# The last norm of a hybrid decoder trunk: weight first, turn to tokens, scale per token on the way out

## The chip, the cores and the metric

The kernel runs on one core of one Trainium2 chip. The metric is the time of one execution on the device in microseconds; the number that counts is the median of several plain runs. A profile was taken in a further execution of its own.

## The reference

`x` has 512 tokens of 1024 features, in float32. Two layers follow each other; each adds a mixer (attention heads and mLSTM heads) and then a convolutional feed-forward network to `x`. What the change touches is the very end:

```
def rms_norm(x, g):
    y = x * lax.rsqrt(jnp.mean(x * x, axis=-1, keepdims=True) + RMS_EPS)
    return y * g
...
        x = x + g2 * conv_ffn(h, ...)        # last layer, last term
    return rms_norm(x, final_g)              # (1, 512, 1024) float32
```

Each token's row of 1024 features is divided by the root of its mean square, and each feature is multiplied by its weight `final_g`. The output has 2,097,152 bytes.

## The kernel before

The residual `xT` lies in SBUF turned round: feature on the partition, token along the row, as eight chunks (`c8`, KD = 8) of 128 features by 512 tokens. `T` is 512, `P` 128, `TT` = 4 tiles of 128 tokens, `L` = 2 layers. The program is written by hand as one stream of instructions per engine, kept in step by semaphores; each `wait_ge` holds the whole engine. The order in a stream is the order of execution.

Weights come in units. SP loads a unit into a ring, ScalarE rounds it into a high part (`high`), GpSimd subtracts to get the low part (`low`), and TensorE makes three passes for each product (`three`, lines 1531 to 1533). The down projection of the feed-forward network is units 40 to 51 of a layer: four pairs of output chunks (q = 0 to 3) of three units each. When a pair is complete in two PSUM banks, VectorE adds it to `xT` (`x_update`, line 1037) and raises `s_xu`. Pair q lies in banks (2, 3), (4, 5), (0, 1), (2, 3). Chunk 7 is added in two halves.

The last unit (`last_unit`) does the first output chunk of its pair, then the second, with two of the three sums of squares put between its products (`sum_squares`, line 1511). GpSimd squares and adds chunks 0 to 5 (`hm` buffer 2), ScalarE squares 6 and 7 (`last_squares`, lines 704 and 711). After the last product TensorE waits for chunk 5's update, runs four filler matmuls (`keep_clock`, line 1526), the last sum of squares for chunk 7, three fillers, and then `spread` (line 1520). The sum lands with a token on each partition in bank 7, columns 0 to 3.

From there the end before goes as follows.

- ScalarE: `norm_root`, the root (line 735).
- VectorE: `rstd`, the reciprocal into `ms` (993) and four diagonal matrices from it (996).
- TensorE: `spread` multiplies ones with the diagonals, so that bank 7 has each token's factor along the row on every partition.
- VectorE: for each chunk, `xT` times final_g times bank 7 into one of three `hm` buffers (1464, `s_fin`).
- TensorE: four transposes of 128x128 for each chunk into bank `c8 % 4` (1983, `s_yT`).
- ScalarE: a copy of the bank to `otok`, which has tokens on the partitions (941, `s_yev`).
- SP: a store for each chunk (523). It holds 128 columns of all 512 tokens: 512 pieces of 512 bytes. At the end SP waits until all eight have landed.

Shapes that come back below: the mixer turns its result with the same kind of transposes (line 1903), the start of the kernel turns `x` (1486), SP's loads of `x` are 128 rows of 4 KB each (392), the loads of `ada_w` and of the first `w_in` units have rows of 2 KB (397, 407), and those of `ffn_down` rows of 1 KB (407).

Of the kernel before, what the change touches and what calls it, by code (L numbers as in the profile page):

```python
# [38 lines left out]
ALU = mybir.AluOpType  # L39
# [3 lines left out]
P = 128  # L43
# [74 lines left out]
def build(nc, x, c, positions, norm1_g, norm2_g, ada_w, ada_b, w_in, cmp_pos, cmp_w1, cmp_w2,  # L118
# [3 lines left out]
    with ctx:  # L122
# [22 lines left out]
        sqb = place("sqb", [P, R, DH], at=cursor[0] + 4 * 4 * T)  # L145
        late_craw = place("late_craw", [P, 2, T], at=cursor[0] + 2 * 4 * T)
        pickw = place("pickw", [P, MH, P], F32R, at=cursor[0] + 5 * 4 * T)
        h_lo = place("h_lo", [P, KD, T], F32R)
        raw_at = cursor[0]
        w_raw = place("w_raw", [P, RAW, SLOT])  # L150
# [122 lines left out]
        def sem(name):  # L273
            return ctx.enter_context(nc.semaphore(name))
# [41 lines left out]
        s_xu = sem("s_xu")  # L316
        s_y1, s_y2, s_z, s_fv, s_fhi, s_flo = (sem(n) for n in (
            "s_y1", "s_y2", "s_z", "s_fv", "s_fhi", "s_flo"))
        s_fin, s_yT, s_yev = sem("s_fin"), sem("s_yT"), sem("s_yev")

        block = ctx.enter_context(nc.Block())

# [1 line left out]
        def pair(i):  # L324
            return bank[2 * i], bank[2 * i + 1]
# [18 lines left out]
        def mix_pair(z):  # L344

            return pair(3 if z == 0 else (1, 0, 2)[(z - 1) % 3])

        def unit_used(eng, l, u):

# [40 lines left out]
        def _(sp):  # L390
# [127 lines left out]
                    load(l, u, load_cols(l, u, ffn_down, (d // 3) * 256, *DOWN_K[d % 3]))  # L518
                    beside(KF + d)

            for c8 in range(KD):
                sp.wait_ge(s_yev, c8 + 1)
                sp.dma_start(out[0].rearrange("(t p) n -> p t n", p=P)[:, :, c8 * P:(c8 + 1) * P],
                             otok[:, :, c8 * P:(c8 + 1) * P]).then_inc(s_out, 16)
            sp.wait_ge(s_out, 16 * KD)


        @block.gpsimd
# [148 lines left out]
        def _(act):  # L677
# [258 lines left out]
                sqrt_table()  # L936
                last_squares(2 * KD + 2 * KD * l, 2 * l + 2, AUNITS if l == 0 else None)
            norm_root(2 * L)
            for c8 in range(KD):
                act.wait_ge(s_yT, c8 + 1)  # L940
                s.activation(otok[:, :, c8 * P:(c8 + 1) * P],
                             bank[c8 % 4].rearrange("p (t n) -> p t n", t=TT), ACT.Copy).then_inc(s_yev, 1)


        @block.vector
        def _(dve):
# [51 lines left out]
            def norm(l, n, chunks, which):  # L998
# [7 lines left out]
                for c8 in range(KD + 1):  # L1006
# [6 lines left out]
                    if c8 >= 1:  # L1013
# [4 lines left out]
                                               in1=h_hi[:, b, :].bitcast(F32),  # L1018
                                               op0=ALU.add, op1=ALU.subtract).then_inc(s_hlo, 1)

            def x_update(l, gate, before=None):

                for q in range(4):
                    if before is not None:
                        before(q)
                    if q == 3:
                        dve.wait_ge(s_half, 2 * l + (1 if gate == 16 else 2))
                    else:
                        unit_used(dve, l, U_OUT + q if gate == 16 else U_DOWN + 3 * q + 2)
                    for e in range(2):  # L1030
                        c8 = 2 * q + e
                        if c8 == KD - 1:
                            unit_used(dve, l, U_OUT + 3 if gate == 16 else UNITS - 1)
                        ps = (pair((q + 2) % 3) if gate == 16 else pair((q + 1) % 3))[e]
                        for a in range(2 if c8 == KD - 1 else 1):
                            part = slice(a * T // 2, (a + 1) * T // 2) if c8 == KD - 1 else slice(0, T)
                            last = v.scalar_tensor_tensor(out=xT[:, c8, part], in0=ps[:, part],  # L1037
                                                          scalar=mod[:, gate + c8:gate + c8 + 1],
                                                          in1=xT[:, c8, part], op0=ALU.mult, op1=ALU.add)
                            if c8 == KD - 1 and a == 0:  # L1040
                                last.then_inc(s_xh, 1)
                        last.then_inc(s_xu, 1)

            def early(j):

# [410 lines left out]

                x_update(l, 40, before_down if l == 0 else None)

            rstd(2 * L)
            dve.wait_ge(s_rb, 2 * L + 1)  # L1460
            for c8 in range(KD):
                if c8 >= 3:
                    dve.wait_ge(s_yT, c8 - 2)
                v.scalar_tensor_tensor(out=hm[:, c8 % 3, :], in0=xT[:, c8, :],
                                       scalar=par_all[:, FROW // P, FROW % P + c8:FROW % P + c8 + 1], in1=bank[7],
                                       op0=ALU.mult, op1=ALU.mult).then_inc(s_fin, 1)


        @block.tensor
        def _(pe):  # L1470
# [110 lines left out]
            def column_unit(u, banks, nk, rhs, first, last, ready=None, between=None):  # L1581

                for kk in range(nk):
# [9 lines left out]
                    if between is not None:  # L1593
                        between(kk)

            def last_unit(u, banks, nk, rhs, first, n, spare):

                for e in range(2):
# [7 lines left out]
                        ins = three(banks[e], w_hi[:, u % HI, at:at + P], w_lo[:, slot_of(l, u), at:at + P], hi, lo,  # L1606
                                    first and kk == 0, kk == nk - 1)
                    ins.then_inc(s_used if e else s_half, 1)
                pe.wait_ge(s_xu, KD * n + 6)
                keep_clock(4, spare)  # L1610
                sum_squares(n, (2,))
                keep_clock(3, spare)
                spread(n)
                if n < 2 * L:
                    keep_clock(6, spare)

            def h_of(k):
# [17 lines left out]
            for l in range(L):  # L1635
# [319 lines left out]
                for d in range(UNITS - U_DOWN):  # L1955
# [19 lines left out]
                    else:  # L1975
                        column_unit(u, pair((q + 1) % 3), k1 - k0, hidden, d % 3 == 0, d % 3 == 2,
                                    made if q == 0 else None)
            for c8 in range(KD):
                pe.wait_ge(s_fin, c8 + 1)
                if c8 >= 4:  # L1980
                    pe.wait_ge(s_yev, c8 - 3)
                for t in range(TT):
                    last = nc.tensor.transpose(bank[c8 % 4][:, t * P:(t + 1) * P],
                                               hm[:, c8 % 3, t * P:(t + 1) * P], ident[:])
                last.then_inc(s_yT, 1)


NAMES = ["x", "c", "positions", "norm1_g", "norm2_g", "ada_w", "ada_b", "w_in", "cmp_pos", "cmp_w1", "cmp_w2",
# [18 lines left out]
```

## Time and profile before

| | us |
|---|---|
| median of 3 plain runs | 1494.6 |
| lowest, highest | 1493.36, 1495.09 |
| the profiled execution | 1491.63 |
| its span (first to last recorded instruction) | 1489.5 |
| TensorE busy | 1437.8 |
| VectorE, ScalarE, GpSimd busy | 607.5, 514.6, 648.5 |
| mean granted clock of TensorE | 0.991 |

The times of rows in a trace count from the start of the span. Engines are PE (TensorE, with PEld for its weight loads), DVE (VectorE), ACT (ScalarE), POOL (GpSimd) and SP, which issues DMAs (SPq). A number in brackets with an arrow says how long the engine was idle before, and who ended that. The granted clock is a share of full speed. The DMA share is the mean busy share of the core's 16 DMA engines, and GB/s is what they moved.

### The profile page before, as it was taken

How to read it: one execution, taken by the hardware profiler on the slowest of the kernel's cores; microseconds unless marked ns; L12 is line 12 of the kernel's file. 1: busy time of each engine (PE TensorE's matmuls, PEld its weight loads, DVE VectorE, ACT ScalarE, POOL GpSimd, SP SyncE). 2: the span in 40 equal slices, each digit the busy share in tenths (PEclk: the TensorE clock that was granted, in tenths of full speed). 3: DMA queues.
4: the chain of work that ended last, by engine and by line, in shares of the span. 5: the costliest groups of instructions: out<-in, count | busy, mean ns of one | idle time of the engine just before them, and what ended most of it. 6: DMA issues, size and time to landing. Idle time of an engine off the chain costs nothing.

```text
span 1489.5 us, 17761 instructions
## 1 busy us (share of the span) xinstructions
PE 1437.8 (97%) x7194; PEld 1186.1 (80%) x7194; DVE 607.5 (41%) x1047; ACT 514.6 (35%) x683; POOL 648.5 (44%) x298
## 2 busy tenths in 40 slices
PE   5799999989999999999999999999999999999998
PEld 5688887877788888888877888787778888888886
DVE  5726356758454444442130563684433121211002
ACT  4312344552333333321132243445424333332112
POOL 0434225233454555444643432343264455554461
PEclk8899999999999999999999999999999999999999
DMA  9632110044266665654332321100022332323221
GB/s 366 193 100 87 57 57 29 1 141 170 80 177 184 195 185 174 193 193 164 124 114 60 114 86 57 57 1 1 29 86 85 91 108 85 113 85 102 90 91 57
DMA packets 185045, 163.19 MB, mean 110 GB/s; under 512 B 16037, under 2 KB 151685, under 8 KB 184965
## 3 DMA queue, kind: packets, MB, share of 16 engines
q1 hardware_dynamic: 183796, 161.83, 34.4%
q8 instruction: 56, 0.92, 0.2%
q10 hardware_dynamic: 1169, 0.25, 0.1%
q14 instruction: 24, 0.20, 0.0%
HBM read 159.96 MB, written 2.10 MB: 109 GB/s over the span
## 4 chain that ended last, share of the span: by engine, by line
PE 81%; issue 6%; DVE 4%; POOL 3%; ACT 3%; POOLq 2%; DMA 1%; DVEq 0%; ACTq 0%; SPq 0%
PE psum L1531 19%; PE psum L1533 18%; PE psum L1532 18%; PE psum L1563 4%; PE psum L1564 4%; PE psum L1566 3%; PE psum L1835 2%; POOL w_lo L555 2%; ACT w_hi L722 1%; PE psum L1572 1%; PE psum L1679 1%; PE psum L1700 1%; PE psum L1497 1%; DVE psum L1052 1%; PE psum L1511 1%
## 5 line engine op out<-in xcount | busy, mean ns | idle before, releaser
L555 POOL TENSOR_TENSOR w_lo<-w_raw,w_hi 128x2048 fp32r<-128x2048 f32 x76 | 350.9, 4617 | 473.4 <-ACT w_hi L722 472.5
L722 ACT ACTIVATE w_hi<-w_raw 128x2048 fp32r<-128x2048 f32 (+2 forms) x104 | 192.9, 1854 | 618.0 <-PE psum L1533 484.4
L1531 PE MATMUL psum<-h_hi,w_hi 128*128 128x512 f32 x928 | 367.1, 396 | 3.1 <-POOL w_lo L555 2.2
L1533 PE MATMUL psum<-h_hi,w_lo 128*128 128x512 f32 x928 | 361.7, 390 | 0.0
L1532 PE MATMUL psum<-h_lo,w_hi 128*128 128x512 f32 x928 | 361.3, 389 | 0.0
L1531 PEld LDWEIGHTS psum<-h_hi,w_hi 128*128 128x128 f32 x928 | 174.4, 188 | 39.6 <-POOL w_lo L555 3.1
L1533 PEld LDWEIGHTS psum<-h_hi,w_lo 128*128 128x128 f32 x928 | 174.2, 188 | 36.9
L1532 PEld LDWEIGHTS psum<-h_lo,w_hi 128*128 128x128 f32 x928 | 174.4, 188 | 34.7
L560 POOL TENSOR_TENSOR w_lo<-w_raw,w_hi 128x1792 fp32r<-128x1792 f32 (+2 forms) x28 | 112.3, 4012 | 143.7 <-ACT w_hi L722 143.7
L1431 DVE SCALAR_TENSOR_TENSOR fy<-psum,par,fy 128x511 f32<-128x511 f32 x44 | 33.0, 750 | 277.9 <-ACT fy L922 277.9
L1531 PE MATMUL psum<-hid_hi,w_hi 128*128 128x512 f32 x352 | 137.9, 392 | 0.0
L1533 PE MATMUL psum<-hid_hi,w_lo 128*128 128x512 f32 x352 | 137.1, 389 | 0.0
L1532 PE MATMUL psum<-hid_lo,w_hi 128*128 128x512 f32 x352 | 137.0, 389 | 0.0
L1563 PE MATMUL psum<-w_hi,h_hi 128*128 128x512 f32 (+1 forms) x320 | 121.7, 380 | 5.7 <-ACT h_hi L745 2.6
L1564 PE MATMUL psum<-w_lo,h_hi 128*128 128x512 f32 (+1 forms) x320 | 119.5, 373 | 0.0
L1037 DVE SCALAR_TENSOR_TENSOR xT<-psum,mod,xT 128x512 f32<-128x512 f32 (+1 forms) x36 | 23.4, 688 | 216.6 <-PE psum L1533 216.3
L1566 PE MATMUL psum<-w_hi,h_lo 128*128 128x512 f32 (+1 forms) x256 | 93.9, 367 | 0.0
L1084 DVE SCALAR_TENSOR_TENSOR psum<-a_raw,cact,psum 128x512 f32<-128x512 f32 x96 | 72.4, 754 | 38.4 <-DMA a_raw<-in_ada_w 31.3
L1835 PE MATMUL psum<-v_sw,pt 128*128 128x65 f32 x640 | 78.6, 276 | 1.9 <-ACT pt L863 1.0
L1835 PEld LDWEIGHTS psum<-v_sw,pt 128*128 128x128 f32 x640 | 75.0, 192 | 6.0 <-issue 4.0
L1533 PEld LDWEIGHTS psum<-hid_hi,w_lo 128*128 128x128 f32 x352 | 66.1, 188 | 13.9
L1531 PEld LDWEIGHTS psum<-hid_hi,w_hi 128*128 128x128 f32 x352 | 66.1, 188 | 13.5
(264 smaller groups left out, 1908.9 us busy)
## 6 DMA issues: line engine op xcount, KB each, us to landing
w_raw<-in_ffn_up SPq DMA_DIRECT2D x88, 512.0 KB, 4.9
a_raw<-in_ada_w SPq DMA_DIRECT2D x56, 512.0 KB, 4.5
w_raw<-in_w_in SPq DMA_DIRECT2D x48, 512.0 KB, 4.5
w_raw<-in_ffn_down SPq DMA_DIRECT2D x32, 512.0 KB, 4.4
w_raw<-in_w_out SPq DMA_DIRECT2D x16, 512.0 KB, 4.3
a_raw<-in_ada_w SPq DMA_DIRECT2D x6, 1024.0 KB, 6.6
a_tok<-in_ada_w SPq DMA_DIRECT2D x6, 1024.0 KB, 7.1
w_raw<-in_ffn_down SPq DMA_DIRECT2D x16, 384.0 KB, 3.0
```

Source lines behind the costliest of these rows:

```text
L555: g.tensor_tensor(w_lo[:, slot_of(l, u), :], w_raw[:, slot_of(l, u), :], w_hi[:, u % HI, :].bitcast(F32), ALU.subtract).then_inc(s_lo, 1)
L560: g.tensor_tensor(w_lo[:, slot_of(l, u), 0:n], w_raw[:, slot_of(l, u), 0:n], w_hi[:, u % HI, 0:n].bitcast(F32), ALU.subtract).then_inc(s_l ...
L722: s.activation(w_hi[:, u % HI, 0:n], w_raw[:, r, 0:n], ACT.Copy).then_inc(s_hi, 1)
L1084: last = v.scalar_tensor_tensor(out=acc if k < KD - 1 else asum[:, g % 2, :], in0=cols[:, kk, :], scalar=cact[:, k:k + 1], in1=acc, op0=AL ...
L1431: v.scalar_tensor_tensor(out=y[:, 1:T], in0=a_ps[:, 0:T - 1], scalar=par[:, FW + KF + f:FW + KF + f + 1], in1=y[:, 1:T], op0=ALU.mult, op1 ...
L1531: m(ps, l_hi, r_hi, start=first, stop=False)
L1532: m(ps, l_hi, r_lo, start=False, stop=False)
L1533: return m(ps, l_lo, r_hi, start=False, stop=last)
L1563: m(ps, h_hi[:, k, tile], hi, start=k == 0, stop=False)
L1564: m(ps, h_hi[:, k, tile], w_lo[:, slot_of(l, u), kk * n:(kk + 1) * n], start=False, stop=False)
L1566: last = m(ps, h_lo[:, k, tile], hi, start=False, stop=k == KD - 1)
L1835: last = m(bank[4 + br][:, h * (DH + 1):(h + 1) * (DH + 1)], pt[:, z % 2, br, h * P:(h + 1) * P], v_sw[:, kb, br, gr, :], start=(kb == 0 a ...
```

## The change

The multiply by `final_g` moves into `x_update` of the last layer. After each pair's update, VectorE drains and writes two chunks of a new tile `fin` = `xT` times the weight. `fin` takes the place of `h_lo`, which is not read any more by then. TensorE turns `fin` to tokens without the per-token factor: `tokens(0)`, for features 0 to 511, right after the last product and ahead of the last sum of squares, and `tokens(1)`, for features 512 to 1023, behind it. A bank (`Y_BANK`) now holds one tile of 128 tokens by 512 features. The fillers, the diagonals and `spread` are left out for this norm. ScalarE copies token tiles 0 and 2 out of PSUM, VectorE 1 and 3, each with the factor `ms[:, t]` as scale, after VectorE's reciprocal (`s_ms`). SP issues eight stores again, each of one token tile by 512 features: 128 pieces of 2048 bytes.

```diff
+        fin = place("fin", [P, KD, T], at=cursor[0])
         h_lo = place("h_lo", [P, KD, T], F32R)
...
+        Y_BANK = ((0, 1, 4, 5), (6, 2, 3, 0))
...
-            for c8 in range(KD):
-                sp.wait_ge(s_yev, c8 + 1)
-                sp.dma_start(out[0].rearrange("(t p) n -> p t n", p=P)[:, :, c8 * P:(c8 + 1) * P],
-                             otok[:, :, c8 * P:(c8 + 1) * P]).then_inc(s_out, 16)
+            for half in range(2):
+                for t in range(TT):
+                    sp.wait_ge(s_yV if t % 2 else s_yA, 2 * half + t // 2 + 1)
+                    cols = slice(half * T, (half + 1) * T)
+                    sp.dma_start(out[0, t * P:(t + 1) * P, cols], otok[:, t, cols]).then_inc(s_out, 16)
...
-            for c8 in range(KD):
-                act.wait_ge(s_yT, c8 + 1)
-                s.activation(otok[:, :, c8 * P:(c8 + 1) * P],
-                             bank[c8 % 4].rearrange("p (t n) -> p t n", t=TT), ACT.Copy).then_inc(s_yev, 1)
+            act.wait_ge(s_ms, 1)
+            for half in range(2):
+                for t in (0, 2):
+                    act.wait_ge(s_yT, half * TT + t + 1)
+                    s.activation(otok[:, t, half * T:(half + 1) * T], bank[Y_BANK[half][t]], ACT.Copy,
+                                 scale=ms[:, t:t + 1]).then_inc(s_yA, 1)
...
+            def finish(c8):
+                return v.tensor_scalar(fin[:, c8, :], xT[:, c8, :],
+                                       par_all[:, FROW // P, FROW % P + c8:FROW % P + c8 + 1], None, ALU.mult)
...
+                    if l == L - 1 and gate == 40:
+                        dve.drain()
+                        for c8 in (2 * q, 2 * q + 1):
+                            finish(c8).then_inc(s_fin, 1)
...
-            rstd(2 * L)
-            dve.wait_ge(s_rb, 2 * L + 1)
-            for c8 in range(KD):
...
+            dve.wait_ge(s_rt, 2 * L + 1)
+            v.reciprocal(ms[:], root[:])
+            dve.drain().then_inc(s_ms, 1)
+            for half in range(2):
+                for t in (1, 3):
+                    dve.wait_ge(s_yT, half * TT + t + 1)
+                    v.tensor_scalar(otok[:, t, half * T:(half + 1) * T], bank[Y_BANK[half][t]], ms[:, t:t + 1],
+                                    None, ALU.mult).then_inc(s_yV, 1)
...
+            def tokens(half):
+                pe.wait_ge(s_fin, 6 if half == 0 else KD)
+                for t in range(TT):
+                    if half and t == TT - 1:
+                        pe.wait_ge(s_yA, 1)
+                    for i in range(4):
+                        last = nc.tensor.transpose(bank[Y_BANK[half][t]][:, i * P:(i + 1) * P],
+                                                   fin[:, half * 4 + i, t * P:(t + 1) * P], ident[:])
+                    last.then_inc(s_yT, 1)
...
-                pe.wait_ge(s_xu, KD * n + 6)
-                keep_clock(4, spare)
-                sum_squares(n, (2,))
-                keep_clock(3, spare)
-                spread(n)
-                if n < 2 * L:
+                if n == 2 * L:
+                    tokens(0)
+                    sum_squares(n, (2,))
+                    tokens(1)
+                else:
+                    pe.wait_ge(s_xu, KD * n + 6)
+                    keep_clock(4, spare)
+                    sum_squares(n, (2,))
+                    keep_clock(3, spare)
+                    spread(n)
                     keep_clock(6, spare)
```

The eight chunks of transposes at the end of TensorE's stream are taken out with their waits.

## Rows read from the trace of the kernel before

**Rows 1.** The page: span, and busy time of each engine.

```profile
span 1489.5 us, 17761 instructions
PE 1437.8 (97%) x7194; PEld 1186.1 (80%) x7194; DVE 607.5 (41%) x1047; ACT 514.6 (35%) x683; POOL 648.5 (44%) x298
```

**Rows 2.** Timeline 1466 to 1495: start, length, engine, line, operation, count [idle before].

```profile
1473.59 0.39 PE L1533 MATMUL psum<-hid_hi,w_lo 128*128 128x512 f32 x1
...
1474.01 0.88 DVE L1037 SCALAR_TENSOR_TENSOR xT<-psum,mod,xT 128x256 f32<-128x256 f32 x2 [5.84 <-PE psum L1533]
...
1474.53 0.81 ACT L711 ACTIVATE hm<-xT 128x256 f32<-128x256 f32 x2 [5.69 <-DVE xT L1037]
...
1475.00 1.05 PE L1511 MATMUL psum<-ones,hm 128*128 128x1 f32 x8
...
1476.09 0.26 ACT L735 ACTIVATE root<-psum,eps 128x4 f32<-128x4 f32 x1 [0.75 <-PE psum L1511]
...
1476.38 0.18 DVE L993 RECIPROCAL ms<-root 128x4 f32<-128x4 f32 x1 [1.50 <-ACT root L735]
...
1476.64 0.87 DVE L996 TENSOR_SCALAR diag<-ident,ms 128x128 f32<-128x128 f32 x4
...
1478.18 5.36 DVE L1464 SCALAR_TENSOR_TENSOR hm<-xT,par_all,psum 128x512 f32<-128x512 f32 x8 [0.66 <-PE psum L1520]
...
1479.67 5.20 ACT L941 ACTIVATE otok<-psum 128x512 f32<-128x512 f32 x8 [3.32 <-PE psum L1983]
```

**Rows 3.** Stretches: length, PE, PEld, DVE, ACT, POOL busy, granted clock, DMA share, GB/s.

```profile
1481.00:1482.00 1.00, 1.00 (x8) 0.76 (x8) 1.00 (x2) 0.94 (x2) 0.00 (x0) 1.00 0.73 214
1482.00:1483.00 1.00, 1.00 (x8) 0.52 (x7) 1.00 (x3) 0.88 (x3) 0.00 (x0) 1.00 0.96 288
...
1487.00:1488.00 1.00, 0.00 (x0) 0.00 (x0) 0.00 (x0) 0.00 (x0) 0.00 (x0) 0.50 0.94 291
1488.00:1489.00 1.00, 0.00 (x0) 0.00 (x0) 0.00 (x0) 0.00 (x0) 0.00 (x0) 0.50 0.53 169
```

**Rows 4.** Timelines of VectorE, GpSimd and ScalarE ahead of the end.

```profile
1442.26 1.41 DVE L1037 SCALAR_TENSOR_TENSOR xT<-psum,mod,xT 128x512 f32<-128x512 f32 x2 [28.51 <-PE psum L1533]
...
1444.10 4.06 POOL L560 TENSOR_TENSOR w_lo<-w_raw,w_hi 128x1792 fp32r<-128x1792 f32 x1 [4.72 <-ACT w_hi L722]
...
1453.20 1.70 ACT L722 ACTIVATE w_hi<-w_raw 128x1792 fp32r<-128x1792 f32 x1 [9.18 <-PE psum L1533]
```

**Rows 5.** Timeline rows of TensorE, then groups by line (count, busy us, mean ns).

```profile
330.22 1.91 PE L1903 MATMUL psum<-ident,mixt 128*128 128x128 f32 x16
...
14.14 5.05 PE L1486 MATMUL psum<-ident,xtok 128*128 128x128 f32 x24
...
1469.94 0.95 PE L1511 MATMUL psum<-ones,hm 128*128 128x1 f32 x8
...
L1082 DVE TENSOR_SCALAR psum<-a_raw,cact 128x512 f32<-128x512 f32 x16 | 12.1, 754 | 3.3 <-issue 2.8 <-DMA a_raw<-in_ada_w 0.5
...
L875 ACT ACTIVATE h_hi<-psum,par 128x512 fp32r<-128x512 f32 x16 | 9.7, 688 | 7.6 <-PE psum L1903 7.6
```

**Rows 6.** Timeline of SP's queue: how long issues take.

```profile
0.80 1.81 SPq L392 DMA_DIRECT2D xtok<-in_x  x4
...
1480.30 0.39 SPq L523 DMA_DIRECT2D out<-otok  x1
```

**Rows 7.** Stretches in which loads run, columns as in rows 3.

```profile
3.00:4.00 1.00, 0.00 (x0) 0.00 (x0) 0.00 (x0) 0.00 (x0) 0.32 (x2) 1.00 0.99 299
...
8.00:9.00 1.00, 0.00 (x0) 0.00 (x0) 0.00 (x0) 0.00 (x0) 0.00 (x0) 1.00 1.00 381
...
24.00:25.00 1.00, 1.00 (x11) 1.00 (x11) 0.86 (x2) 0.00 (x0) 0.00 (x0) 1.00 1.08 418
...
1444.50:1445.00 0.50, 0.50 (x3) 0.39 (x3) 0.00 (x0) 0.00 (x0) 0.50 (x1) 1.00 1.01 342
...
1445.50:1446.00 0.50, 0.50 (x4) 0.42 (x3) 0.00 (x0) 0.00 (x0) 0.50 (x1) 1.00 1.06 375
```

More of the change, by code:

```diff
@@ L318, in build @@
             "s_y1", "s_y2", "s_z", "s_fv", "s_fhi", "s_flo"))
-        s_fin, s_yT, s_yev = sem("s_fin"), sem("s_yT"), sem("s_yev")
+        s_fin, s_yT, s_yA, s_yV = sem("s_fin"), sem("s_yT"), sem("s_yA"), sem("s_yV")
+        s_ms = sem("s_ms")
         block = ctx.enter_context(nc.Block())
@@ L519, in _ @@
                     beside(KF + d)
-            for c8 in range(KD):
-                sp.wait_ge(s_yev, c8 + 1)
-                sp.dma_start(out[0].rearrange("(t p) n -> p t n", p=P)[:, :, c8 * P:(c8 + 1) * P],
-                             otok[:, :, c8 * P:(c8 + 1) * P]).then_inc(s_out, 16)
-            sp.wait_ge(s_out, 16 * KD)
+            for half in range(2):
[3 more added lines that the diff above has]
+                    sp.dma_start(out[0, t * P:(t + 1) * P, cols], otok[:, t, cols]).then_inc(s_out, 16)
+            sp.wait_ge(s_out, 16 * 2 * TT)
         @block.gpsimd
@@ L1457, in _ @@
                 x_update(l, 40, before_down if l == 0 else None)
-            rstd(2 * L)
-            dve.wait_ge(s_rb, 2 * L + 1)
-            for c8 in range(KD):
[L1462 to L1466, printed above, removed]
+            dve.wait_ge(s_rt, 2 * L + 1)
[6 more added lines that the diff above has]
+                                    None, ALU.mult).then_inc(s_yV, 1)
         @block.tensor
@@ L1977, in _ @@
                                     made if q == 0 else None)
[L1978 to L1985, printed above, removed]
 NAMES = ["x", "c", "positions", "norm1_g", "norm2_g", "ada_w", "ada_b", "w_in", "cmp_pos", "cmp_w1", "cmp_w2",
```

## The prediction

> **What bounds the kernel now.** I read the page first: TensorE is busy 97% of a span of 1489.5 us [rows 1]. The change touches only the end, so next comes the timeline of the last 24 us [rows 2]. The last matmul of the last projection starts at 1473.59. What follows is a relay: VectorE adds it to the residual (1474.01), ScalarE squares (1474.53), TensorE sums (1475.00), ScalarE takes the root (1476.09), VectorE inverts it (1476.38) and makes diagonals (1476.64), TensorE spreads them, VectorE multiplies eight chunks (1478.18, 5.36 us), TensorE turns them, ScalarE copies them out, and the first store is issued at 1480.30 [rows 6]. ScalarE's last copy ends at 1479.67 + 5.20 = 1484.87, yet the span ends 4.6 us later. The reader should see there that compute does not set the end.
>
> The table of 1 us stretches says what does [rows 3]. The DMA engines carry 214 GB/s in 1481 to 1482, then about 285 in each of six stretches (the first, 288 at a share of 0.96, and the last, 291 at 0.94, are shown), and 169 in 1488 to 1489. At 285 the first stretch is filled for 0.75 us and the last for 0.58: data runs from 1481.25 to 1488.58. GB/s times us gives KB, and the eight stretches add up to the 2.1 MB of the output, so the queue never lacks work once it starts. Hence the end is
>
> first issue 1480.30 + 0.95 to the first byte + 7.33 of data + 0.92 after the last byte = 1489.5.
>
> A change here gains by what it takes off the first store's start and by what it adds to the rate. Shorter copies behind the first store are worth nothing.
>
> **The change, part by part.**
>
> 1. *Eight extra multiplies by the norm's weight (finish), six of them early.* They follow the residual update of their pair, on a VectorE that waits over 20 us before the next pair (28.51 us idle before the third pair [rows 4]). I price one at 0.70 to 0.75 us, from that pair's updates (1.41 for two) [rows 4] and a tensor_scalar of 128x512 [rows 5]; the lower side would be a 128x128, 0.87/4 = 0.22 us [rows 2]. The third pair is at 1443.7 to 1445.2, beside GpSimd's subtraction from 1444.10 to 1448.16 [rows 4]. If the two slow each other fully, that subtraction ends 1.5 us later; TensorE frees the next weight buffer only at 1453.20, when it passes to the next unit, so 5 us cover it. Cost 0. Chunks 6 and 7 come after the last update (ends 1474.89): 1474.95 to 1476.4. VectorE is next wanted for the reciprocal, later than that (below). Cost 0; without that cover it would be at most 0.5 us.
>
> 2. *The first 16 transposes ahead of the last sum of squares.* They replace four filler matmuls, and wait for nothing: their six semaphore counts are there since 1445, and only the first four chunks are used. They start at 1473.82, when the last matmul has issued. Sixteen such transposes span 1.91 us in the mixer, the last one modelled 0.27 long, so one per (1.91 - 0.27)/15 = 0.11 us [rows 5]: the sum of squares can start at 1473.82 + 16 x 0.11 = 1475.58. The squares are ready at 1474.53 + 0.81 = 1475.34. The sum's eight passes took 0.95 us where nothing held them up [rows 5], so it ends at 1476.53 instead of 1475.00 + 1.05 = 1476.05: **0.48 us later**. This is the one thing queued behind the moved work that the end waits for. Upper bound: the 24 transposes at the start of the kernel took 5.05 us, 0.21 each [rows 5], which would make it 2.1 us later. Lower bound: the sum cannot start before 1475.34, 0.24 us later. I take 0.48, as the mixer's row has the same granted clock, shapes and neighbours.
>
> 3. *Root and reciprocal.* Root 0.26, a hop of 0.04 on each side, reciprocal 0.18, drain and hop 0.1: from 1476.53 the scale is ready at 1477.13.
>
> 4. *Gone: diagonals, spreading, the multiply, and the turn of the first chunk.* Before, the first copy by ScalarE started at 1479.67. Now it starts at 1477.13 on a bank long full. A ScalarE copy out of PSUM that takes its scale from SBUF costs 0.69 [rows 5], so the first is out at 1477.82 and the first store is issued at 1477.84: **2.46 us earlier**. The second comes from VectorE, 0.70 to 0.75, at 1477.88.
>
> 5. *Second half.* TensorE begins its 16 transposes at about 1476.45 (chunks 6 and 7 are ready at 1476.4). The last four wait for ScalarE's first copy, 1477.82, when the first twelve have just issued (1476.45 + 12 x 0.11 = 1477.77); all are done by 1478.5. ScalarE's four copies end 1477.8, 1478.5, 1479.2, 1479.9; VectorE's 1477.9, 1478.6, 1479.3, 1480.1. Each bank is full before its engine comes to it.
>
> 6. *Issues.* SP's first issue of a 256 KB store took 0.39, four loads of 128 rows took 1.81, 0.45 each [rows 6]. A store now has 128 rows where it had 512. Eight at 0.39 to 0.45 are issued by 1480.9 to 1481.4; that is 256 KB per 0.45 us, above 580 GB/s, so the queue stays supplied. Even at 0.65, the pace of ScalarE's copies before (5.20/8 [rows 2]), it would be 400 GB/s. Cost 0.
>
> 7. *The rate.* No store of 2 KB rows is in this trace. Rows from both sides: stores of 512 B rows ran at 285 GB/s [rows 3]; loads of 1 KB rows at 342 to 375 in four half-microsecond stretches (two shown), mean 360, share 1.03; loads of 2 KB rows at 381 (share 1.00) to 418 (1.08) [rows 7]. Time of one row on one of 16 engines, share counted in: 1 KB 16 x 1024 x 1.03 / 360 = 46.9 ns, 2 KB 16 x 2048 x 1.00 / 381 = 86.0 and with 1.08 / 418 84.7, mean 85.3 ns. That is 38.4 ns per KB and 8.5 ns per row. For 512 B the line gives 27.7 ns, and the stores show 16 x 512 x 0.96 / 285 = 27.6. Stores therefore lie on the loads' line, and 2 KB stores should need 85.3 ns a row: 369 GB/s at the stores' share of 0.96, 410 at the loads' best. I take the middle, 390: 2097 KB / 390 = **5.4 us instead of 7.33**. Ends: 285 (7.33 us) and 418 (5.0 us). One row speaks for the low end: the loads of x, with 4 KB rows, show 299 GB/s at share 0.99 in their first full microsecond [rows 7], though small transfers of another queue ran beside them.
>
> The Trainium skill, DMA: Bandwidth & Descriptors, section "Why small descriptors are slow", puts some 3 cycles on each packet beside its 32-byte beats. An estimate by that page is 19 beats' time for 16 at 512 B and 67 for 64 at 2 KB, 13% more rate, 323 GB/s, 6.5 us, span 1486.2. The measured step from 1 KB to 2 KB loads (360 to 400, the middle of the two rows, 11%) is larger than the page's 4.5%, so I let the measured line decide.
>
> **The sum**: 1477.84 + 0.95 + 5.4 + 0.92 = 1485.1, 4.4 us under 1489.5: 2.5 from the earlier start, 1.9 from the rate. The profiled execution took 1491.63, 2.13 beyond its span; with 4.4 less it is 1487.2. The median of the plain runs is 1494.6, 2.97 above the profiled one, and I carry the difference over: **1490.2 us**, 0.29% faster.
>
> **The rivals.**
>
> *A. The stores stay at about 285 GB/s.* What limits is then the path to HBM and not the row length. For: every full stretch of stores is at a share of about 0.95 and none rises above 291, and the 299 of x. Against: the common line of point 7. End 1477.84 + 0.95 + 7.33 + 0.92 = 1487.0, a gain of 2.5: 1492.1, 0.17%, within 0.2%.
> The Trainium skill, same page, section "Specifications", has 512 B as the least transfer for line rate; by that rule the longer rows would buy nothing and A is what comes. The trace disagrees in so far as its 2 KB loads run at 381 to 418 beside 285.
>
> *B. The transposes hold the root up.* The sum waits behind them at the slow pace, 0.21 us each: sum 2.1 us later instead of 0.48, end 1486.7, gain 2.8: 1491.8. For: the row of the kernel's start. Against: the granted clock is still 1.00 at 1482 to 1483, after the spread and most transposes [rows 3], and the mixer's row, in which the same transposes came after dense matmuls.
>
> *C. Slower than before: 128-row stores use the engines badly.* Each store now gives one engine eight rows instead of 32; if part of the engines gets none, or each idles between stores, the rate falls. The end comes later than before from 1489.5 - 1478.79 - 0.92 = 9.8 us of data on, that is below 214 GB/s. With half of the engines at the loads' 418/16 = 26.1 GB/s it is 209 GB/s, 10.0 us, end 1489.7: 1494.8, and a step further (164 GB/s, 12.8 us) is over 0.2% slower. For: nothing but that such a store isn't in the trace. Against: loads of x cut into 128 rows ran at share 0.99.
>
> *D. Another wait, or something late in the second half*, costing 0.5 to 1.5 us of the forecast at full rate: 1490.7 to 1491.7.
>
> **How the numbers follow.** Forecast 0.56 (1489.4 to 1491.0 with its terms' bounds and the runs' scatter); A 0.20, B 0.05, C 0.05, D 0.14. 0.2% is 3.0 us, about what a measurement of this kernel can tell from no change. Faster by more: the forecast's 0.56 almost whole, most of D, part of B: 0.66. Slower by over 0.2%: a part of C, and scatter: 0.04. The rest, 0.30, within. The runs of before lay 1.7 us apart, so the range goes from 1488.6, the 418 GB/s end with scatter, to 1493.3, past A's 1492.1 by as much.
>
> **What would show it.** First transposes from about 1473.8, the last sum of squares at about 1475.6, root at 1476.6. ScalarE's and VectorE's first copies at about 1477.1, first issue at 1477.8, first bytes at 1478.8. Stretches at 369 to 410 GB/s tell the rate right; 285 tells A; a sum of squares after 1476.5 tells B; a DMA share well under 0.9 between the first and last byte tells C. Last byte at 1484.2. The forecast is wrong if the span shrinks by under 3 us; above all point 7 carries it.

## The result, and the profile after

Plain runs of the changed kernel have a median of 1488.05 us (8 runs, 1486.93 to 1493.59), those of the kernel before, taken beside them and earlier, 1493.38 us (8 runs, 1491.94 to 1495.09). The ratio is 0.9967, with a 95% interval of 0.9956 to 0.9979: 0.33% faster. Measured once more (e5, below), it is 0.9974 (0.9961 to 0.9987). The forecast was 1490.2, 0.29% faster, with a range of 1488.6 to 1493.3. The direction of the gain came as forecast, and its size nearly so; the time itself lies 0.55 us below the range.

The profiled execution of the changed kernel took 1490.55 us, with a span of 1488.8. That is only 0.7 us less span than before, although the plain runs differ by about 5. So the first thing to compare is not the span but the stretch that was changed. This is the end in the timeline (start, length, engine, line, operation, count, idle time before):

```profile
1477.36 0.39 PE L1549 MATMUL psum<-hid_hi,w_lo 128*128 128x512 f32 x1
...
1477.59 1.91 PE L1619 MATMUL psum<-ident,fin 128*128 128x128 f32 x16
1477.79 0.88 DVE L1049 SCALAR_TENSOR_TENSOR xT<-psum,mod,xT 128x256 f32<-128x256 f32 x2 [5.85 <-PE psum L1549]
1478.31 0.81 ACT L716 ACTIVATE hm<-xT 128x256 f32<-128x256 f32 x2 [5.70 <-DVE xT L1049]
1478.76 0.88 DVE L1030 TENSOR_SCALAR fin<-xT,par_all 128x512 f32<-128x512 f32 x2
...
1479.33 0.95 PE L1527 MATMUL psum<-ones,hm 128*128 128x1 f32 x8
...
1480.32 0.26 ACT L740 ACTIVATE root<-psum,eps 128x4 f32<-128x4 f32 x1 [1.20 <-PE psum L1527]
1480.62 0.18 DVE L1476 RECIPROCAL ms<-root 128x4 f32<-128x4 f32 x1 [0.98 <-ACT root L740]
1480.86 2.42 ACT L948 ACTIVATE otok<-psum,ms 128x512 f32<-128x512 f32 x4 [0.28 <-DVEq L1477]
1480.92 2.73 DVE L1481 TENSOR_SCALAR otok<-psum,ms 128x512 f32<-128x512 f32 x4
1481.58 4.49 SPq L529 DMA_DIRECT2D out<-otok  x8
```

The last matmul of the last product starts at 1477.36. In the trace of before it started at 1473.59 [rows 2], 3.77 us earlier. From there to the end of the span it is 1488.8 - 1477.36 = **11.44 us**, where it was 1489.5 - 1473.59 = **15.91**. The changed part gained 4.47 us, and the traced execution had lost 3.77 of them before it came there. Sixteen transposes now stand ahead of the sum of squares, the root follows 2.96 us after the last matmul (before 2.50), the copies start 3.5 after it, and the first store is issued 4.22 after it, where it was 6.71.

The stretches of 1 us from the first byte on (length, busy times, granted clock, DMA share, GB/s; compare [rows 3]):

```profile
1482.00:1483.00 1.00, 0.26 (x3) 0.02 (x1) 1.00 (x3) 1.00 (x3) 0.00 (x0) 1.00 0.55 209
1483.00:1484.00 1.00, 0.00 (x0) 0.00 (x0) 0.64 (x1) 0.28 (x1) 0.00 (x0) 1.00 1.03 385
...
1486.00:1487.00 1.00, 0.00 (x0) 0.00 (x0) 0.00 (x0) 0.00 (x0) 0.00 (x0) 0.50 1.02 387
1487.00:1488.00 1.00, 0.00 (x0) 0.00 (x0) 0.00 (x0) 0.00 (x0) 0.00 (x0) 0.50 0.93 356
```

The full stretches carry 379 to 387 GB/s, where they carried about 285 (288 and 291 in [rows 3]). At 383, their mean, the first stretch is filled for 0.55 us and the last for 0.93: data runs from 1482.45 to 1487.93, 5.48 us.

Where the other 3.77 us went is seen 650 us earlier. TensorE waits 1.61 us for ScalarE in the second layer's projection, in the changed kernel up to 800.27, and some 1.8 us later its matmuls take 0.63 us in place of 0.39. Timeline rows and stretches of the changed kernel:

```profile
800.27 0.50 PE L1579 MATMUL psum<-w_hi,h_hi 128*128 128x512 f32 x1 [1.61 <-ACT tok L823]
...
801.52 0.39 PE L1580 MATMUL psum<-w_lo,h_hi 128*128 128x512 f32 x1
801.75 0.56 PE L1582 MATMUL psum<-w_hi,h_lo 128*128 128x512 f32 x1
802.11 0.63 PE L1579 MATMUL psum<-w_hi,h_hi 128*128 128x512 f32 x1
...
803.00:804.00 1.00, 1.00 (x4) 0.80 (x3) 0.00 (x0) 0.00 (x0) 0.95 (x1) 0.50 0.00 0
...
1039.00:1040.00 1.00, 1.00 (x4) 0.33 (x3) 0.00 (x0) 0.00 (x0) 1.00 (x1) 0.50 0.00 0
```

The same place in the trace of the kernel before, whose instructions are the same there:

```profile
799.71 0.50 PE L1563 MATMUL psum<-w_hi,h_hi 128*128 128x512 f32 x1 [1.61 <-ACT tok L818]
...
803.00:804.00 1.00, 1.00 (x6) 0.81 (x5) 0.00 (x0) 0.00 (x0) 0.42 (x1) 1.00 0.00 0
```

The idle time is 1.61 us in both. In one execution the granted clock then falls to 0.50 (1.2 of 2.4 GHz) from 801.8 to 805.2, in the other it stays. Lining up the VectorE instructions of both traces gives the price: the changed kernel's trace is 0.55 us late up to 800, 2.14 behind this stretch, and 3.77 behind a second one from 1037.3 to 1040.8. Each costs 1.6 us. The 0.55 comes from the start: the clock is low in both from about 26 us on, before up to 49.5 and in the changed kernel up to 50.9.

### The profile page after: what moved, and what is told of

Its sections match the earlier page's. It is cut to its first block, busy times and chain, and to the rows that moved or that the text cites. A ratio compares the mean times of both kernels' runs of the same rounds, so it can differ in the third digit from the quotient of the medians.

```text
span 1488.8 us, 17728 instructions
## 1 busy us (share of the span) xinstructions
PE 1434.8 (96%) x7179; PEld 1184.6 (80%) x7179; DVE 618.9 (42%) x1047; ACT 512.3 (34%) x679; POOL 649.0 (44%) x298
## 4 chain that ended last, share of the span: by engine, by line
PE 81%; issue 6%; DVE 4%; ACT 3%; POOL 3%; POOLq 2%; DMA 1%; DVEq 0%; ACTq 0%; SPq 0%
PE psum L1547 19%; PE psum L1549 18%; PE psum L1548 18%; PE psum L1579 4%; PE psum L1580 4%; PE psum L1582 3%; PE psum L1866 2%; POOL w_lo L560 2%; ACT w_hi L727 1%; PE psum L1588 1%; PE psum L1710 1%; PE psum L1731 1%; PE psum L1513 1%; DVE psum L1068 1%; PE psum L1527 1%
## 5 line engine op out<-in xcount | busy, mean ns | idle before, releaser
L1548 PEld LDWEIGHTS psum<-hid_lo,w_hi 128*128 128x128 f32 x352 | 66.1, 188 | 13.5
```

What stands on the lines that cost most here:

```text
L1548: m(ps, l_hi, r_lo, start=False, stop=False)
```

## The experiments

Tails are counted from the start of the last product's last matmul to the end of the span, so that nothing ahead of them enters. The ratio is estimated from single runs, those of a kernel against those of before taken beside them (35 for e1 to e4, 24 for e5 to e7, 17 for e8 and e9), and need not be the quotient of two medians of the table.

| kernel | last matmul | span | tail | fastest run | median (runs) | ratio to before (95%) |
|---|---|---|---|---|---|---|
| before | 1473.59 | 1489.5 | 15.91 | 1491.36 | 1493.37 (35) | |
| e1 before again | 1475.02 | 1490.9 | 15.88 | 1491.40 | 1493.00 (12) | 0.9993 (0.9981 to 1.0005) |
| e3 wide stores only | 1474.56 | 1490.5 | 15.94 | 1491.81 | 1493.23 (12) | 0.9999 (0.9985 to 1.0013) |
| e2 rows of 512 bytes | 1474.09 | 1487.2 | 13.11 | 1488.45 | 1491.93 (12) | 0.9978 (0.9966 to 0.9990) |
| changed | 1477.36 | 1488.8 | 11.44 | 1486.93 | 1488.05 (8) | 0.9967 (0.9956 to 0.9979) |
| e5 changed again | 1473.72 | 1485.2 | 11.48 | 1486.92 | 1490.24 (12) | 0.9974 (0.9961 to 0.9987) |
| e4 sum first | 1480.36 | 1491.4 | 11.04 | 1486.50 | 1489.60 (12) | 0.9964 (0.9951 to 0.9978) |
| e6 new tail | 1477.65 | 1488.4 | 10.75 | 1486.59 | 1488.72 (12) | 0.9964 (0.9951 to 0.9977) |
| e9 new tail again | 1479.99 | 1490.8 | 10.81 | 1486.37 | 1487.62 (12) | 0.9965 (0.9953 to 0.9977) |
| e7 fillers | 1474.92 | 1485.7 | 10.78 | 1487.98 | 1488.25 (7) | 0.9964 (0.9950 to 0.9978) |
| e8 fillers placed | 1474.51 | 1485.3 | 10.79 | 1487.03 | 1487.47 (5) | 0.9955 (0.9940 to 0.9971) |

**e1: the kernel before, as a control.** No edit.

> The kernel before, unchanged, as a control for the level. Theory 1 (the tail gave what was summed; the level of a run is set by how many short stretches at the lower TensorE clock it has): no difference from before, ratio 1.000 within 0.1%, single runs scatter over 2 to 4 us, and the difference between two traces lies in stretches of some 4 us at a granted clock of 0.50. From the last product's last matmul to the end of the span 15.9 us again, whatever the span. Theory 2 (the change also made the part ahead of the tail, or what lies outside the span, shorter): the time outside the span of this kernel is 2.1 us in each run, against 1.75 in the changed kernel's runs; under theory 1 alone it would be the same 1.75.

Measured: no difference, ratio 0.9993, and the tail is 15.88. Single runs of before scatter more than expected, from 1491.36 to 1498.83, 7.5 us. This trace has no stretch at the lower clock behind 60 us either, yet its last matmul starts 1.43 us later than the first trace's: the low stretch at the start lasts to 52.4 us where it lasted to 49.5. Outside the span the runs of this kernel spend 1.7 to 2.7 us, median 1.86; the 35 runs of before have a median of 1.81 and a mean of 1.94, the changed kernel's eight a median of 1.75. The 2.13 of the first profiled execution was one draw. Theory 2 loses most of its ground there, not all: 16 of the 35 lie above 1.85 us, and none of the changed kernel's above 1.80 (nor of e5's twelve). That is worth 0.2 us in the mean at most; why is open, as e4's and e7's runs, of changed kernels too, go up to 2.5 and 3.0.

**e2: the changed kernel, stores in pieces of 512 bytes.**

```diff
-        otok = place("otok", [P, TT, D], at=mixt_at)
+        otok = place("otok", [P, TT, 8, P + 8], at=mixt_at)
...
-                    sp.dma_start(out[0, t * P:(t + 1) * P, cols], otok[:, t, cols]).then_inc(s_out, 16)
+                    sp.dma_start(out[0, t * P:(t + 1) * P, cols].rearrange("p (c n) -> p c n", n=P),
+                                 otok[:, t, half * 4:(half + 1) * 4, 0:P]).then_inc(s_out, 16)
```

> The changed kernel with 512-byte pieces in its stores: otok is padded between chunks of 128 columns, the copies skip the pads, and a store reads four pieces of 512 bytes per token. Same order, same start. Row length sets the rate: stretches at about 285 GB/s, data 7.33 instead of 5.48 us, last matmul to end 11.44 + 1.85 = 13.3 us, 1.85 us over the changed kernel and 0.2% under before. If the path to HBM and not the row length set the rate, it would stay at 383 GB/s and 11.4 us. If what lies outside the span goes with the number of pieces, it is 2.1 us here; if with something else, 1.75.

Its stretches of 1 us (the last is 1.2):

```profile
1479.00:1480.00 1.00, 0.00 (x0) 0.00 (x0) 1.00 (x3) 1.00 (x2) 0.00 (x0) 1.00 0.73 210
1480.00:1481.00 1.00, 0.00 (x0) 0.00 (x0) 0.38 (x1) 0.02 (x1) 0.00 (x0) 1.00 0.98 288
...
1485.00:1486.00 1.00, 0.00 (x0) 0.00 (x0) 0.00 (x0) 0.00 (x0) 0.00 (x0) 0.50 1.09 321
1486.00:1487.20 1.20, 0.00 (x0) 0.00 (x0) 0.00 (x0) 0.00 (x0) 0.00 (x0) 0.50 0.30 86
```

Data from 1479.27 to 1486.32, 7.05 us, a mean of 297 GB/s. The tail is 13.11, 1.67 longer than the changed kernel's; 13.3 was expected. So the row length sets the rate: 297 against 383 GB/s with the same order and the same start. Two things differ beside it: `otok` has gaps between its pieces, and the eight issues span 5.84 us in place of 4.49. The shares of 0.97 to 1.09 in the full stretches speak against DMA engines that wait for either. The rate is a little better than before's 285, above all late (321), when no engine writes the tile any more; that this is the reason is not shown. The time outside the span (1.76) does not go with the number of pieces.

**e3: the kernel before with stores of 2 KB rows, nothing else.**

```diff
-            for c8 in range(KD):
-                sp.wait_ge(s_yev, c8 + 1)
...
+            for half in range(2):
+                sp.wait_ge(s_yev, 4 * half + 4)
+                for t in range(TT):
+                    cols = slice(half * T, (half + 1) * T)
+                    sp.dma_start(out[0, t * P:(t + 1) * P, cols], otok[:, t, cols]).then_inc(s_out, 16)
```

> The kernel before with only its stores changed: one store for each token tile and each half of the features (2048-byte pieces), four of them issued once four chunks are copied, four at the end. The rate alone: first issue moves from 1480.30 to 1479.67 + 4 x 0.65 + 0.1 = 1482.4, 2.1 us later; data 5.5 instead of 7.33 us, so the end is 0.3 us later or the same: ratio 1.000. If the rate alone carried the gain of the change, it would be 1.9 us faster. Stretches at 380 GB/s, last matmul to end 15.9 to 16.3 us.

Timeline rows, and a stretch of its stores:

```profile
1474.56 0.39 PE L1534 MATMUL psum<-hid_hi,w_lo 128*128 128x512 f32 x1
...
1483.25 4.50 SPq L525 DMA_DIRECT2D out<-otok  x8
...
1485.00:1486.00 1.00, 0.22 (x3) 0.00 (x0) 0.00 (x0) 0.80 (x2) 0.00 (x0) 1.00 1.03 389
```

The rate is there (389), but the first store is issued 8.69 us after the last matmul instead of 6.71, as all four chunks of a half must be copied first. The tail is 15.94 and the ratio 0.9999. The faster rate alone gains nothing in the old order; it needs token tiles that are whole when they leave PSUM, and that is what the new order of multiply, transposes and banks brings.

**e4: the sum of squares ahead of all transposes.**

```diff
                 if n == 2 * L:
-                    tokens(0)
-                    sum_squares(n, (2,))
-                    tokens(1)
+                    pe.wait_ge(s_xu, KD * n + 6)
+                    keep_clock(4, spare)
+                    sum_squares(n, (2,))
+                    tokens(0)
+                    tokens(1)
```

> The changed kernel with the last sum of squares ahead of all transposes (four fillers before it, as in the kernel before). Theory: the 16 transposes ahead of it cost 0.48 us, so sum, root and first copies come 0.4 to 0.5 us earlier, last matmul to end 11.0 instead of 11.44, unless the first bank is now late (its four transposes are done 0.1 us before the scale is ready). If the moved transposes cost nothing, the end stays at 11.4; if the banks are late, 11.5 or more. Against before 4.9 us faster.

Timeline rows:

```profile
1480.36 0.39 PE L1549 MATMUL psum<-hid_hi,w_lo 128*128 128x512 f32 x1
...
1481.78 1.05 PE L1527 MATMUL psum<-ones,hm 128*128 128x1 f32 x8
...
1482.69 3.69 PE L1619 MATMUL psum<-ident,fin 128*128 128x128 f32 x32
1482.87 0.26 ACT L740 ACTIVATE root<-psum,eps 128x4 f32<-128x4 f32 x1 [0.75 <-PE psum L1527]
...
1484.14 4.49 SPq L529 DMA_DIRECT2D out<-otok  x8
```

The sum starts 1.42 us after the last matmul (changed kernel 1.97), the root 2.51 (2.96), the first store is issued 3.78 after it (4.22). The tail is 11.04, 0.40 shorter, although VectorE now waits 0.46 us for its first bank. The forecast's 0.48 us for the transposes in front of the sum is borne out: in the changed kernel the root comes 2.96 - 2.50 = 0.46 us later than before.

**e5: the changed kernel once more.** No edit.

> The changed kernel, unchanged, once more beside new runs of before. Theory 1 (the tail gives 4.5 us and all else is scatter of the TensorE clock ahead of it): last matmul to end 11.44 again; the ratio lies at 1 - 4.5/1493.4 = 0.9970 within its interval, and the median near 1488.9. Theory 2 (the change also shortens something ahead of the tail, by the 0.5 to 0.9 us that the first measurement shows over the tail): ratio 0.9964 or lower again, and the last matmul earlier than in before's traces where both have no stretch at the lower clock behind 60 us.

Its last matmul, in a trace without any stretch at the lower clock from 60 us to the tail:

```profile
1473.72 0.40 PE L1549 MATMUL psum<-hid_hi,w_lo 128*128 128x512 f32 x1
```

The trace of before, which has no such stretch either, has it at 1473.59. The tail is 11.48. The ratio is 0.9974, higher than the first 0.9967; the median 1490.24 is 1.3 us above the expected 1488.9, and the fastest run, 1486.92, is the first measurement's 1486.93. Theory 2 falls: nothing ahead of the tail became shorter, 1473.72 against 1473.59 in the two traces, whose low stretch at the start ends at 49.5 and 50.0 us. Of these twelve runs, five lie at 1486.9 to 1487.9, four at 1490.1 to 1491.4 and three at 1493.2 to 1493.4; in the first measurement five, two and one. The median moves by over 2 us with how many runs fall into which group. The means hold still: they lie 4.18 us under those of before in the first measurement and 4.33 in this one, and the median of all twenty runs of the changed kernel is 1489.07, 4.3 under before's 1493.37.

**e6: a tail put together from the above.** Two groups of transposes stand ahead of the sum, the first token tile lies in two banks and is copied in halves by both engines, and tiles 2 and 3 are stored as rows of 4 KB.

```diff
+        Y_BANK = (0, 4, 5, 6, 2, 3, 0, 1)
+        Y_SEQ = ((0, 0), (1, 0), (0, 1), (1, 1), (2, 0), (2, 1), (3, 0), (3, 1))
...
+            for t, c0, c1, na, nv in ((0, 0, T, 1, 1), (1, 0, T, 1, 2), (0, T, D, 2, 2), (1, T, D, 2, 3),
+                                      (2, 0, D, 3, 4), (3, 0, D, 4, 5)):
...
-                    tokens(0)
-                    sum_squares(n, (2,))
-                    tokens(1)
+                    tokens(0, 2)
+                    sum_squares(n, (2,))
+                    tokens(2, 8)
```

> A tail put together from what the runs showed: two groups of transposes ahead of the last sum of squares and the rest behind it; the first token tile copied in halves by ScalarE and VectorE from two banks, so that the first store can go 0.2 us sooner; token tiles 2 and 3 stored as rows of 4096 bytes. Sum ends as in e4_sum_first, first issue 3.6 us after the last matmul (changed kernel 4.22, e4 3.78), data 5.3 us, last matmul to end 10.7 to 10.9 instead of 11.44; 5.1 us faster than before. If rows of 4 KB are slower than rows of 2 KB (the loads of x at the start showed 299 GB/s), the data takes 6 us and the end is at 11.4.

Timeline rows and three stretches, the first of 2 KB rows, the others of 4 KB rows:

```profile
1477.65 0.39 PE L1552 MATMUL psum<-hid_hi,w_lo 128*128 128x512 f32 x1
...
1481.34 3.12 SPq L530 DMA_DIRECT2D out<-otok  x6
...
1483.00:1484.00 1.00, 0.00 (x0) 0.00 (x0) 0.87 (x2) 0.12 (x1) 0.00 (x0) 1.00 1.00 375
...
1485.00:1486.00 1.00, 0.00 (x0) 0.00 (x0) 0.00 (x0) 0.00 (x0) 0.00 (x0) 1.00 1.01 403
1486.00:1487.00 1.00, 0.00 (x0) 0.00 (x0) 0.00 (x0) 0.00 (x0) 0.00 (x0) 1.00 1.02 410
```

The first store is issued 3.69 us after the last matmul, the data takes 5.3 us (1482.20 to 1487.50), and the tail is 10.75 as expected. Rows of 4 KB run at 403 to 410 GB/s. The stretch between, at 399, is mostly of 2 KB rows: 213 packets, where a full stretch of 4 KB rows has 105 to 116.

**e7: fillers in TensorE's idle times.** e6 with these.

```diff
-                    keep_clock(6, spare)
+                    keep_clock(13 if n == 1 else 6, spare)
...
+                            if l == 1 and u == 2 and t == 2:
+                                keep_clock(6, 7)
                             tile_free(l, group, t)
```

> e6_best_tail with TensorE's two longest idle times behind 60 us filled with bf16 fillers: seven more behind the spread of layer 0's second norm (idle 1.96 us there), six in layer 1's second unit ahead of token tile 2 (idle 1.61 us). If the stretches at the lower clock come from these idle times, none is seen behind 362 and 800 us, the mean granted clock of the runs is nearer to 0.991, and the mean of the runs falls by 0.5 to 1 us against e6_best_tail, as each stretch costs 1.6 us and four places have them now and then. If they come from something else, they are seen there as before; if the fillers delay the work behind them, the last matmul of a clean trace is later than 1473.6.

The idle 1.96 us ahead of 362 was still in its trace: the fillers stood behind the spread, and the idle time is at another place, so half of the edit did not do what it says. The other half did; of the idle time at 800, 0.30 us is left. No stretch at the lower clock was seen behind 60 us. Seven runs went into the comparison, one of them above 1490.

**e8: the fillers at the right place.** e6 with the six of e7, and these.

```diff
                     u = U_OUT + q
+                    if l == 0 and q == 2:
+                        keep_clock(8, 2)
                     pe.wait_ge(s_lo, l * UNITS + u + 1)
```

> e6_best_tail with fillers at the two places of the longest idle time: in e7_fillers the seven extra ones stood behind the spread, and the idle 1.96 us at 362 us was still there, since it lies ahead of the third unit of w_out; now eight fillers stand right there, and six ahead of token tile 2 in layer 1's second unit as in e7. If the stretches at the lower clock follow from these idle times, the traced run has none at 362 and 800 us, and fewer runs than in e6_best_tail lie 3 us or more above the fastest; mean 0.5 to 1 us lower. If they follow from something else, the spread of the runs stays: 5 of 12 at a mean clock of 0.987 or less.

The eight fillers, and the stretch in which the changed kernel's clock had been 0.50:

```profile
360.86 1.90 PE L1545 MATMUL psum<-triT,identb 128*128 128x512 bf16 x8
...
802.00:804.00 2.00, 2.00 (x10) 1.66 (x9) 0.00 (x0) 1.44 (x2) 2.00 (x1) 1.00 0.00 0
```

Of the two idle times 0.22 us (ahead of 362.98) and 0.30 us (ahead of 800.75) are left, and the clock stays. Five runs went into the comparison, all between 1487.03 and 1488.13. With e7 that is 1 of 12 runs above 1489.3 us, against 11 of 24 in e6 and e9, which have none of these fillers. If each run had the chance 11/24, 1 or none of 12 would come up about once in 140 times; but 11 of 24 is a small count too, and when both are drawn from one pot it is once in 38. The limit of 1489.3 was set after the runs. The median 1487.47 and the ratio 0.9955 are the lowest of all, but the interval overlaps that of e9 beside it (0.9965), so it is not shown that this kernel is faster than e6.

**e9: e6 once more, beside e8.** No edit.

> e6_best_tail once more, as the control beside e8 on the same chip, and for the question of the level: last matmul to end 10.75 again, ratio to before 1 - 5.1/1493.4 = 0.9966 within its interval, with 4 or 5 of 12 runs 3 us or more above the fastest. If the level had moved for a reason that lies with the kernel, e6 and e9 would agree better with each other than two sets of runs of before do.

Tail 10.81, ratio 0.9965, five of twelve runs above 1489.5. Its traced execution had four stretches at the lower clock, those at 310, 364, 1030 and 1040. At 802 to 804, behind TensorE's idle time, the clock is 1.00:

```profile
310.00:312.00 2.00, 2.00 (x5) 0.54 (x4) 0.48 (x2) 0.00 (x0) 2.00 (x2) 0.50 0.00 0
364.00:366.00 2.00, 2.00 (x6) 1.57 (x7) 1.85 (x3) 0.00 (x0) 0.00 (x0) 0.58 1.09 320
802.00:804.00 2.00, 1.20 (x4) 0.77 (x5) 0.00 (x0) 2.00 (x3) 2.00 (x1) 1.00 0.67 195
1030.00:1032.00 2.00, 2.00 (x5) 0.54 (x4) 0.00 (x0) 0.62 (x1) 1.31 (x2) 0.50 0.00 0
1040.00:1042.00 2.00, 2.00 (x3) 0.70 (x3) 0.88 (x3) 0.00 (x0) 1.86 (x3) 0.54 0.04 8
```

The matmuls behind TensorE's idle times at these five places, of the same trace:

```profile
309.59 2.00 PE L1890 MATMUL psum<-mqk 128*128 128x512 f32 x2 [0.77 <-DVE mws L1409]
...
363.94 0.50 PE L1550 MATMUL psum<-h_hi,w_hi 128*128 128x512 f32 x1 [1.95 <-POOL w_lo L561]
...
802.80 0.50 PE L1582 MATMUL psum<-w_hi,h_hi 128*128 128x512 f32 x1 [1.61 <-ACT tok L824]
...
1029.72 1.86 PE L1890 MATMUL psum<-mqk 128*128 128x512 f32 x2 [0.55 <-ACT acol L876]
...
1039.98 1.95 PE L1890 MATMUL psum<-mqk 128*128 128x512 f32 x2 [0.77 <-DVE mws L1409]
```

So the clock fell behind idle times of 0.77, 1.95, 0.55 and 0.77 us, and not behind the one of 1.61, behind which it fell in the changed kernel's first trace. The length of the idle time alone does not decide it. The kernel before has such stretches too: e3's trace has one, with a clock of 0.50 from 364 to 366. The last matmul starts at 1479.99; only e4's, with four such stretches too, starts later (1480.36). In e5 and e8, which have none, it starts at 1473.72 and 1474.51. The number of stretches also fits the groups of runs in e5: the traced executions of the changed kernel and its variants e4, e6 and e9 took 1486.92 us with none (e5), 1490.55 and 1490.19 with two (the first trace, e6), 1493.13 and 1492.57 with four (e4, e9), and 2 x 1.6 = 3.2 us is near the distance of the groups. Their tails differ by 0.7 us at most.

The new tail is 0.7 us shorter than the changed kernel's in each of the four traces that have it (10.75, 10.78, 10.79 and 10.81 against 11.44 and 11.48). In plain runs that is below what can be told apart: ratios of 0.9964 and 0.9965 (e6, e9) stand beside 0.9967 and 0.9974.

## Why the prediction was right or wrong

**The start (points 2 to 4).** Counted from the last matmul, the sum was forecast 1.99 after it (1.97 measured), the root 2.98 (2.96), the first copy 3.54 (3.50), the first issue 4.25 (4.22). The pace of 0.11 us per transpose and the 0.69 us of a scaled copy held. The groups of this kernel at the end (count, busy us, mean ns):

```profile
L1030 DVE TENSOR_SCALAR fin<-xT,par_all 128x512 f32<-128x512 f32 x8 | 14.9, 1906 | 0.4
...
L1481 DVE TENSOR_SCALAR otok<-psum,ms 128x512 f32<-128x512 f32 x4 | 2.7, 743 | 0.1
...
L948 ACT ACTIVATE otok<-psum,ms 128x512 f32<-128x512 f32 x4 | 2.4, 689 | 0.3 <-DVEq L1477 0.3
```

**The rate (point 7).** 383 GB/s for the forecast 390, 5.48 us for 5.4. The line through the loads' rows held for stores too (85.3 ns for a row of 2 KB, and 16 x 2048 x 1.02 / 387 = 86.3 by the stretch at 1486), and rival A with 285 is out. The 390 was the middle between shares of 0.96 and of 1.08, a choice that no row decided; the share came out at 1.02. (The upper of the two rates is 16 x 2048 x 1.08 / 85.3 = 415, not 410, which moves nothing.) e2 shows that it is the row length: 297 GB/s at 512 bytes in the same order, +29% at 2 KB. Rows of 4 KB fit as well: the line gives 8.5 + 4 x 38.4 = 162 ns, e6's stretch gives 16 x 4096 x 1.02 / 410 = 163. The Trainium skill, DMA: Bandwidth & Descriptors, section "Specifications", takes 512 B for line rate; the measurement disagrees. The 13% that I estimated from its section "Why small descriptors are slow" is under half of the step measured.

**The sum.** Issue 4.22, 0.87 to the first byte (0.95), 5.48 of data, 0.87 behind (0.92): 11.44, where 15.91 - 4.4 = 11.5 was forecast; the data took 0.08 us more and the two ends 0.13 less, which partly cancel. Rival B: the transposes ran at 0.11 us, not 0.21. Rival C: shares of 0.93 to 1.03, no engine missing. Rival D: no further wait. Point 6 had its issues too short: 4.49 us for the eight, 0.56 each, in place of 0.39 to 0.45. That is 467 GB/s, still above the rate, and cost nothing.

**The step that failed is the last: from the gain to a time.** It reads "I carry the difference over" and adds the gain to the median of three runs, 1494.6. That median was a high draw: with 8 runs it is 1493.38, with 35 it is 1493.37. This is 1.2 of the 2.15 us by which 1490.2 misses 1488.05. The other 0.9 is luck: the eight runs of the changed kernel fell well, five of eight in its lowest group; e5's twelve have a median 2.2 us higher for the same code, and all twenty together one of 1489.07, inside the range and within 0.1 us of 1493.37 - 4.4 = 1488.97. The range allowed about 1 us of scatter below the fastest case, taken from three runs 1.7 us apart, while single runs of one kernel lie up to 7.5 us apart. What was in the profile and I did not use: the idle times of TensorE ahead of the tail, and that the profiled execution had no stretch at the lower clock behind 50 us, so that most other executions would be slower, as 33 of the 35 runs are. It was a good ruler for the tail (forecast 4.4, measured 4.47) and a bad one for the level of a median. The fastest runs free both of the level: 1491.36 (of 35) - 1486.93 (of 8; 1486.92 of e5's 12) = 4.43 us, which is the tail's 4.47.

**Point 1 was mis-sized, without cost.** Early multiplies were priced at 0.70 to 0.75 us each and "if the two slow each other fully, that subtraction ends 1.5 us later". The timeline of VectorE and GpSimd beside each other shows something else:

```profile
1387.70 4.68 DVE L1030 TENSOR_SCALAR fin<-xT,par_all 128x512 f32<-128x512 f32 x2
...
1388.03 4.06 POOL L565 TENSOR_TENSOR w_lo<-w_raw,w_hi 128x1792 fp32r<-128x1792 f32 x1 [4.72 <-ACT w_hi L727]
1392.06 1.22 POOL L573 TENSOR_TENSOR hm<-xT 128x512 f32<-128x512 f32 x1
```

Two multiplies take 4.68 us instead of 1.4. The first takes 0.48, and the second stands still until GpSimd's subtraction is through (1388.03 + 4.06 = 1392.09) and takes 4.28 as the profile counts it; the group above has a mean of 1906 ns over the eight. GpSimd's subtraction is not slowed at all (4.06 us, as in [rows 4]). It is the same in all three pairs. VectorE's idle time of over 20 us before the next pair covers it. Without a subtraction beside them the last two take 0.88 together. The Trainium skill, SBUF — State Buffer, section "Who interferes with whom", says that a VectorE instruction in a mode that uses two ports, as `tensor_scalar` can, and GpSimd contend for one pair of ports, which whoever issues first holds for its whole instruction while the other is blocked; the trace agrees, with 4.28 us beside a subtraction of 4.06. By the forecast's own price the last pair would have been ready at 1476.4, 1.5 us after the last update; it was ready 0.97 after it.

## What to carry to other kernels

Split the end of a store-bound kernel into first issue, lag, bytes over rate, and lag behind: only the first and the third changed by more than 0.1 us in these runs, and a faster rate is lost if it makes the first store wait (e3). A line through the time per row of loads of 1 and 2 KB foretold the rate of stores of 2 KB within 2% and fits those of 512 bytes and 4 KB. Forecast a gain from the trace, but a time only from the spread of many runs: count the places where TensorE is idle for a microsecond or two, and compare means, fastest runs and tails counted from one instruction when two kernels differ by less than the scatter.

## What the runs showed of the hardware

- Stretches of some 3.4 us at a granted clock of 0.50 (801.8 to 805.2 in the changed kernel's trace) come in some executions of a kernel and not in others, behind idle times of 0.55 to 1.96 us that are the same in all. One costs 1.6 us of dense matmuls. An idle time of 1.61 us was followed by one in the changed kernel's first trace and not in e9's. Filling two of these idle times went with 1 of 12 runs in the slower groups against 11 of 24. That the idle times have a part in it is made likely by this count and by the places, not proved; why one execution keeps its clock and the next does not stays open.
- Stores: 297 GB/s with pieces of 512 bytes, 383 with 2 KB, 403 to 410 with 4 KB, issued from one queue.
- A VectorE multiply of 128x512 from SBUF to SBUF takes 0.44 to 0.48 us alone and 4.28 us when it comes up during a GpSimd subtraction of 4.06 us, which is not slowed.
